# The modulation's products on VectorE, one weight slab at a time, with the matrix engine left only the sums over partitions

**Profile.** One profiled execution on the slowest core, in us unless ns is written; L12 is line 12 of the kernel. 1 busy time (PEld: TensorE's weight loads), 2 busy tenths in 40 slices (PEclk: granted clock), 3 DMA queues, 4 the chain that ended last, 5 costly groups with the idle time before them and its releaser, 6 DMA issues. The chain is left out here.

```text
span 3502.7 us, 45916 instructions
## 1 busy us (share of the span) xinstructions
PE 3187.5 (91%) x19092; PEld 2586.3 (74%) x19092; DVE 1855.9 (53%) x3108; ACT 1480.5 (42%) x2404; POOL 0.2 (0%) x4
## 2 busy tenths in 40 slices
PE   7899987699997998999998799999988999978899
PEld 5789976588995666777774367777746788855799
DVE  5648766355865655423357743343464434366655
ACT  5446555154655443313243533232464323253544
POOL 0000000000000000000000000000000000000000
PEclk9999989999998999999999899999999999989899
DMA  6565553256553213444431134444243233231365
GB/s 218 169 206 168 178 159 113 73 175 198 175 168 110 65 61 97 128 137 132 133 96 36 54 114 135 130 134 131 76 145 115 90 96 97 78 95 37 118 184 156
DMA packets 281727, 436.19 MB, mean 125 GB/s; under 512 B 14672, under 2 KB 125520, under 8 KB 281520
## 3 DMA queue, kind: packets, MB, share of 16 engines
q1 hardware_dynamic: 278912, 428.80, 39.6%
q10 hardware_dynamic: 2608, 4.46, 0.4%
HBM read 432.16 MB, written 1.05 MB: 124 GB/s over the span
## 5 line engine op out<-in xcount | busy, mean ns | idle before, releaser
L1736 DVE TENSOR_TENSOR wlo_t<-raw_t,whi_t 128x1024 fp32r<-128x1024 f32 (+2 forms) x640 | 753.0, 1187 | 1190.7 <-ACT whi_t L1086 1190.2
L1086 ACT ACTIVATE whi_t<-raw_t 128x1024 fp32r<-128x1024 f32 (+2 forms) x640 | 652.3, 1027 | 1235.8 <-PE bank L661 1170.9
L659 PE MATMUL bank<-xn_hi,whi_t 128*128 128x256 f32 (+1 forms) x2720 | 923.9, 340 | 85.4 <-DVE wlo_t L1736 29.8
L661 PE MATMUL bank<-xn_hi,wlo_t 128*128 128x256 f32 (+1 forms) x2720 | 904.8, 333 | 0.0
L660 PE MATMUL bank<-xn_lo,whi_t 128*128 128x256 f32 (+1 forms) x2720 | 904.7, 333 | 0.0
L659 PEld LDWEIGHTS bank<-xn_hi,whi_t 128*128 128x128 f32 x2720 | 524.7, 193 | 174.7 <-issue 61.9
L660 PEld LDWEIGHTS bank<-xn_lo,whi_t 128*128 128x128 f32 x2720 | 525.3, 193 | 48.5 <-issue 2.2
L661 PEld LDWEIGHTS bank<-xn_hi,wlo_t 128*128 128x128 f32 x2720 | 524.3, 193 | 49.2
L659 PE MATMUL bank<-mlp_hi,whi_t 128*128 128x512 f32 (+1 forms) x1024 | 375.4, 367 | 0.0
L661 PE MATMUL bank<-mlp_hi,wlo_t 128*128 128x512 f32 (+1 forms) x1024 | 371.5, 363 | 0.0
L660 PE MATMUL bank<-mlp_lo,whi_t 128*128 128x512 f32 (+1 forms) x1024 | 371.4, 363 | 0.0
(11 more groups left out here) (407 smaller groups left out, 4181.6 us busy)
## 6 DMA issues: line engine op xcount, KB each, us to landing
bg_t<-in_w_mod SPq DMA_DIRECT2D x192, 512.0 KB, 3.8
raw_t<-in_w_mlp_in SPq DMA_DIRECT2D x128, 512.0 KB, 3.7
raw_t<-in_w_mlp_out SPq DMA_DIRECT2D x128, 512.0 KB, 4.2
raw_t<-in_ffn_w_up SPq DMA_DIRECT2D x80, 512.0 KB, 4.4
raw_t<-in_gla_w_in SPq DMA_DIRECT2D x48, 512.0 KB, 3.8
raw_t<-in_ffn_w_down SPq DMA_DIRECT2D x44, 512.0 KB, 4.7
raw_t<-in_xattn_wkv SPq DMA_DIRECT2D x32, 512.0 KB, 4.5
raw_t<-in_od_w_in SPq DMA_DIRECT2D x24, 512.0 KB, 3.9
```

The source lines that it names most:

```text
L659: nc.tensor.matmul(out, hi[:, kk - k0, col], x_hi, start=start, stop=False)
L661: ins = nc.tensor.matmul(out, lo[:, kk - k0, col], x_hi, start=False, stop=stop)
L1086: nc.scalar.activation(k.pair[s % NPAIR][0][:, 0:size], k.raw[s % NRAW][:, 0:size], ACT.Copy).then_inc(*k.w_hi.up(s))
L1736: nc.vector.tensor_tensor(lo, k.raw[s % NRAW][:, 0:size], hi.bitcast(F32), ALU.subtract).then_inc(*k.w_lo.up(s))
```

**Starting point.**

- median of three runs: 3501.92 us (3501.22 to 3509.1)
- profiled execution, its own time: 3504.32 us
- its span in the trace: 3502.7 us
- TensorE matmuls busy: 3187.5 us (91%), 19092 instructions
- VectorE busy: 1855.9 us (53%), 3108 instructions
- ScalarE busy: 1480.5 us (42%), 2404 instructions
- mean granted TensorE clock: 0.959 of full speed
- `w_mod` transfers: 192 of 512 KB, median 3.8 us from issue to landing

**Task.**

```python
def first_block(x, mem, ...):
    for layer in range(2):
        h = h + mix                      # attention and pooling, or gating and delta rule
        h = h + memory_cross_attention(rmsnorm(h, ...), mem_n, ...)
        h = h + conv_ffn(rmsnorm(h, ...), ...)
...
    mod_l = (silu_c @ w_mod[i] + b_mod[i])[:, None, :]      # silu_c: 1 x 1024, w_mod[i]: 1024 x 6144
    mod_c = (silu_cc @ w_mod[i] + b_mod[i])[None, None, :]
    sh1_l, sc1_l, gt1_l, sh2_l, sc2_l, gt2_l = jnp.split(mod_l, 6, axis=-1)
    sh1_c, sc1_c, gt1_c, sh2_c, sc2_c, gt2_c = jnp.split(mod_c, 6, axis=-1)
```

**Patch.** The modulation is taken by whole vectors (24 groups of 1,024 columns, 8 steps of 128 rows each, 192 steps of 512 KB as before). In a step VectorE multiplies the 128 x 1,024 slab by the row's factor and adds it to an accumulator, once for each of the two samples. After eight steps TensorE sums the two accumulators over the partitions with four products of 512 columns, whose stationary matrix `pick` puts vector r of a batch into row r. Three vectors share one bank, one copy by ScalarE, one batch of four transposes, and three additions of the bias. The steps have new places: slabs and a few attention and delta steps of the first stack, and slabs of the first three MLPs; a step's buffer is now freed by VectorE. The calls that named a number of steps (`fill(2, ...)`) become `modulate(...)` at the same places, with the number taken from a plan.

```diff
-MOD_GROUPS = [(layer, g) for layer in range(LAYERS2) for g in range(6 * D // BG_N)]
-MOD_STEPS = KD // BG_K
+MOD_STEPS, MOD_BATCH = KD, 3
+MOD_ABOVE = 22016
+MOD_BATCHES = 6 * LAYERS2 // MOD_BATCH
...
-        self.beside = {s for s, (p, _, _, _) in self.slab.items()
-                       if p.name in ("w_mlp_in", "w_mlp_out") and p.index < LAYERS2 - 1 and s % 2 == 0}
+        self.mod_steps, self.places, self.mod_due = self.modulation_steps(), [], {}
+        self.beside = {at[1] for at in self.mod_steps if at[0] == "slab"}
...
-        bg_t = tile(ctx, "bg_t", BG_K * BG_N * NBG)
-        self.modrow = tiles(ctx, "modrow", 2, BG_N)
+        bg_t = tile(ctx, "bg_t", BG_N * NBG)
+        self.modrow = tile(ctx, "modrow", BG_N // 2)
...
-        self.bg = [bg_t[:, i * BG_K * BG_N:(i + 1) * BG_K * BG_N].rearrange("p (k n) -> p k n", k=BG_K)
-                   for i in range(NBG)]
+        self.bg = [bg_t[:, i * BG_N:(i + 1) * BG_N] for i in range(NBG)]
...
+        tile(st, "below", MOD_ABOVE)
+        self.mod_acc = tiles(st, "mod_acc", 2, BG_N)
+        st.close()
...
+    def modulation_steps(self):
+
+        by_product, steps = {}, {}
+        for s, (p, _, _, _) in self.slab.items():
+            by_product.setdefault((p.name, p.index), []).append(s)
+        for layer in range(2):
+            for i, s in enumerate(by_product["xattn_wq", layer]):
+                steps["slab", s] = 1 - i % 2
+            for i in (2, 4, 6, 8):
+                steps[("x", layer), i] = 1
+            for s in by_product["xattn_wo", layer]:
+                steps["slab", s] = 0
+            for i, s in enumerate(by_product["ffn_w_up", layer]):
+                if i in (8, 16, 24, 32):
+                    steps["slab", s] = 1
+            for i, s in enumerate(by_product["ffn_w_down", layer]):
+                steps["slab", s] = int(i % 2 == 0 and i < 16)
+        for n in range(2):
+            for li in range(1, 5):
+                steps["delta", n, li] = 1
+        for layer in range(LAYERS2 - 1):
+            slabs = sorted(by_product["w_mlp_in", layer] + by_product["w_mlp_out", layer])
+            for i, s in enumerate(slabs):
+                steps["slab", s] = int(i % 10 < 8 and i < 60)
+        assert sum(steps.values()) == 6 * LAYERS2 * MOD_STEPS
+        return steps
+
+    def plan_modulation(self):
+
+
+        step = summed = turned = added = 0
+        for at in self.places:
+            groups, before = step // MOD_STEPS, (summed, turned)
+            end = step + self.mod_steps.get(at, 0)
+            sums = range(summed, groups)
+            summed = groups
+            turns = range(turned, before[0] // MOD_BATCH)
+            turned = before[0] // MOD_BATCH
+            adds = range(added, before[1])
+            added = before[1]
+            rows = range(before[0] // MOD_BATCH, summed // MOD_BATCH)
+            if at[0] == "mod":
+                turns, adds = range(turns.start, summed // MOD_BATCH), range(adds.start, summed // MOD_BATCH)
+                turned = added = summed // MOD_BATCH
+                assert added > 2 * at[1] + (at[2] > 3), at
+            self.mod_due[at] = dict(steps=range(step, end), sums=sums, rows=rows, turns=turns, adds=adds)
+            step = end
+        assert added == MOD_BATCHES
...
-    def fill(n, at, through=False):
-
-        ended = len(mod["done"])
-        for _ in range(n):
-            while mod["turned"] < ended:
-                turn_mod()
-            if mod["step"] == len(MOD_GROUPS) * MOD_STEPS:
-                break
-            i = mod["step"]
-            g, part = divmod(i, MOD_STEPS)
-            k.order.append(("mod", i))
-            if part == 0 and g:
-                pe.wait_ge(*k.mod_act.at(("rows", g - 1)))
-            pe.wait_ge(*k.bg_in[i % NBG].at(i))
-            pe.wait_ge(*k.evac_dve.at("silu_c"))
-            for j in range(BG_K):
-                ins = nc.tensor.matmul(k.mod_bank[32 * j:32 * j + 32, 0:BG_N], k.silu_c[:, BG_K * part + j, :],
-                                       k.bg[i % NBG][:, j, :], start=(part == 0), stop=(part == MOD_STEPS - 1))
-            ins.then_inc(*k.mod_sum.up(("step", i), *([("group", g)] if part == MOD_STEPS - 1 else [])))
-            mod["step"] += 1
-            if part == MOD_STEPS - 1:
-                mod["done"].append(g)
-                if not through:
-                    break
-        k.mod_at[at] = (len(mod["done"]), mod["turned"])
-
-    def turn_mod():
-        g = mod["done"][mod["turned"]]
-        pe.wait_ge(*k.mod_act.at(("rows", g)))
-        bank = take(("mod", g))
-        for j in range(BG_N // P):
-            ins = nc.tensor.transpose(bank[:, j * P:(j + 1) * P], k.modrow[:, g % 2, j * P:(j + 1) * P], k.ident)
-        ins.then_inc(*k.mod_sum.up(("turned", g)))
-        mod["turned"] += 1
-
-    def finish_modulation(layer, parts):
-        due = sum(l < layer or (l == layer and g * BG_N < parts * D) for l, g in MOD_GROUPS)
-        fill(max(0, due * MOD_STEPS - mod["step"]), ("mod", layer, parts), True)
-        while mod["turned"] < min(due, len(mod["done"])):
-            turn_mod()
-        k.mod_at["turned", layer, parts] = (len(mod["done"]), mod["turned"])
+    def modulate(at):
+
+        if not k.mod_due:
+            k.places.append(at)
+            return
+        due = k.mod_due[at]
+        k.order.extend(("mod", i) for i in due["steps"])
+        if at[0] != "mod":
+            for b in due["turns"]:
+                turn_rows_of(b)
+        for g in due["sums"]:
+            r = g % MOD_BATCH
+            if r == 0 and g:
+                pe.wait_ge(*k.mod_act.at(("rows", g // MOD_BATCH - 1)))
+            pe.wait_ge(*k.mod_dve.at(("step", MOD_STEPS * g + MOD_STEPS - 1)))
+            for part in range(4):
+                half, sample = divmod(part, 2)
+                ins = nc.tensor.matmul(k.mod_bank[32 * part:32 * part + 32, :], k.con("pick", 32 - r, 32),
+                                       k.mod_acc[:, sample, half * 512:(half + 1) * 512], start=(r == 0),
+                                       stop=(r == MOD_BATCH - 1))
+            ins.then_inc(*k.mod_sum.up(("sum", g)))
+        if at[0] == "mod":
+            for b in due["turns"]:
+                turn_rows_of(b)
+
+    def turn_rows_of(b):
+        pe.wait_ge(*k.mod_act.at(("rows", b)))
+        bank = take(("mod", b))
+        for j in range(4):
+            ins = nc.tensor.transpose(bank[:, j * P:(j + 1) * P], k.modrow[:, j * P:(j + 1) * P], k.ident)
+        ins.then_inc(*k.mod_sum.up(("turned", b)))
...
             if s in k.beside:
-                fill(1, ("slab", s))
+                modulate(("slab", s))
...
-        done, _ = k.mod_known.get(at, (0, 0))
-        while copied[0] < done:
-            g = copied[0]
-            act.wait_ge(*k.mod_sum.at(("group", g)))
-            if g >= 2:
-                act.wait_ge(*k.mod_sum.at(("turned", g - 2)))
-            nc.scalar.activation(k.modrow[:, g % 2, :], k.mod_bank[:, 0:BG_N], ACT.Copy).then_inc(
-                *k.mod_act.up(("rows", g)))
-            copied[0] += 1
+        for b in k.mod_due.get(at, {}).get("rows", ()):
+            act.wait_ge(*k.mod_sum.at(("sum", MOD_BATCH * b + MOD_BATCH - 1)))
+            if b:
+                act.wait_ge(*k.mod_sum.at(("turned", b - 1)))
+            nc.scalar.activation(k.modrow, k.mod_bank, ACT.Copy).then_inc(*k.mod_act.up(("rows", b)))
...
-    def mod_add(at):
-
-        _, turned = k.mod_known.get(at, (0, 0))
-        while added[0] < turned:
-            g = added[0]
-            layer, i = MOD_GROUPS[g]
-            n, count = i * BG_N // P, BG_N // P
-            dve.wait_ge(*k.mod_sum.at(("turned", g)))
-            bias = k.vec("b_mod", layer * 6 * KD + n, count).unsqueeze(2).to_broadcast([P, count, 2])
-            parts = k.banks.of(("mod", g))[:, 0:BG_N].rearrange("p (n q r) -> p n r q", n=count, q=BG_K)[:, :, 0:2, :]
-            out = k.mod_v[:, layer, n:n + count, :]
-            nc.vector.tensor_reduce(out, parts, AX_X, ALU.add).then_inc(*k.mod_dve.up())
-            k.banks.give(("mod", g), k.mod_dve.now())
-            dve.wait_ge(*k.mod_dve.now())
-            nc.vector.tensor_tensor(out, out, bias, ALU.add).then_inc(*k.mod_dve.up(("mod", g)))
-            added[0] += 1
+    def mod_biased(b):
+
+        dve.wait_ge(*k.mod_sum.at(("turned", b)))
+        bank = k.banks.of(("mod", b)).rearrange("p (n h s r) -> p h n s r", n=4, h=2, s=2)
+        for r in range(MOD_BATCH):
+            layer, which = divmod(MOD_BATCH * b + r, 6)
+            bias = k.vec("b_mod", (layer * 6 + which) * KD, KD).rearrange("p (h n) -> p h n", h=2)
+            out = k.mod_v[:, layer, which * KD:(which + 1) * KD, :].rearrange("p (h n) s -> p h n s", h=2)
+            ins = nc.vector.tensor_tensor(out, bank[:, :, :, :, r], bias.unsqueeze(3).to_broadcast([P, 2, 4, 2]), ALU.add)
+        ins.then_inc(*k.mod_dve.up(("mod", b)))
+        k.banks.give(("mod", b), k.mod_dve.now())
+
+    def modulate(at):
+
```

(142 more changed lines are left out.)

**Estimate beforehand.** TensorE was taken as the bound where most of the change acts: 79 and 57 us gained, 31 and 7 us added, net 98; 3502 - 98 + 20 (VectorE's passes) - 10 (finishing passes, lighter start) = about 3414 us, 8 in 10 between 3375 and 3465.

**Effect.** The edit cost 0.78% of the run time.

The changed kernel took 3531.94 us (median of four runs, 3530.31 to 3532.53) beside 3503.3 us of the kernel before: a ratio of 1.0078 (95% interval 1.0061 to 1.0096), 0.8% slower. The forecast was 3414 us, with a range that ended at 3465.

The account below looks back on a forecast made before the run.

Parts of the forecast that it names:

- VectorE's passes in the first stack: First stack's 48 steps: sums wait for their vector's last step and steps sit in short chains; 20 us charged.
- the filler's cost in the MLPs: Saturated MLP slices: 79 us of removed TensorE matmuls and transposes come off the path in full.
- the filler outside the MLPs: Outside the saturated MLP slices: two thirds of 86 us removed, 57 us, counted as gain; the rest filled waits.
- the passes hidden: Beside MLP slabs: three quarters of about 480 us of VectorE passes cost nothing, at some 80% load with a step.
- such a wait: First stack: sums must wait for their vector's last step, as a 256-token slab lasts about 3 us; within 20 us.
- The sum over removed and added matmuls: On TensorE: 165 us of matmuls and transposes removed, 31 us of sums and 7 us of transposes added.
- the length of a pass: On VectorE: each of 384 passes over 1,024 columns takes 1.25 us, about 480 us in all.
- The count of tenths: Digits of the matmuls' place in the profile: they add to 75, of which 36 lie in saturated MLP slices.
- The strongest way to the other side: VectorE's queue: 2.5 us steps delay subtractions or evictions at most of 192 places, 173 us, about 3567 us; slower 0.05.

**Why the prediction was wrong.**

**What decided the outcome.** The changed kernel took 3531.9 us, 28.6 us more than the one before, where 88 us less were forecast (3414 us). The sums over partitions were put one slab too early in the MLPs. With them a slab later, and nothing else changed, the kernel took 3487.8 us, and was 0.4% faster than the one before instead of 0.8% slower. The second cause is the lost filler: TensorE's clock fell in the delta rule, which took 19 us longer; unread products at the old places took 11.5 us of that back in the stage, 8.3 us of the whole. With both cures the kernel took 3477.5 us, 25 us faster than before and still 63 us above the forecast. For what is left the runs show two terms of the sum that were too favourable: VectorE's passes in the first stack (37 us, where 20 were charged) and the filler's cost in the MLPs (60 us by the trace, where 79 were counted). The rest probably lies in the filler outside the MLPs, counted as 57 us of gain; no run divides it further.

**The step that failed first: 20 us for everything that VectorE's passes do to others.** The prediction charged these 20 us for the first stack alone. In the MLPs it held the passes hidden, at no cost, because VectorE would be some 80% busy beside a slab with a step. Over layer 0's MLP, where three slabs in four have one, it was 66% busy (252.2 of 383.5 us), and still late, because a share says nothing on when a given pass ends. The trace of the changed kernel shows it. VectorE around the end of the first vector of layer 0's MLP (start us, us, what):

```profile
1457.13 1.23 DVE L2618 TENSOR_TENSOR mlpt<-mlpt 128x1024 f32<-128x1024 f32 x1 [2.16 <-ACT mlpt L1707]
1458.28 1.22 DVE L2622 TENSOR_TENSOR mlp_lo<-mlpt,mlp_hi 128x1024 fp32r<-128x1024 f32 x1
1459.41 1.22 DVE L1777 TENSOR_TENSOR wlo_t<-raw_t,whi_t 128x1024 fp32r<-128x1024 f32 x1
1460.55 2.47 DVE L1810 SCALAR_TENSOR_TENSOR mod_acc<-bg_t,silu_c,mod_acc 128x1024 f32<-128x1024 f32 x2
```
and TensorE at that time:

```profile
1458.39 0.39 PE L708 MATMUL bank<-xn_hi,wlo_t 128*128 128x512 f32 x1
1463.07 1.93 PE L660 MATMUL bank<-mod_acc,con_t 128*32 128x512 f32 x8 [4.29 <-DVE mod_acc L1810]
1464.93 0.80 PE L706 MATMUL bank<-xn_hi,whi_t 128*128 128x512 f32 x1
1465.53 0.63 PE L707 MATMUL bank<-xn_lo,whi_t 128*128 128x512 f32 x1
```
VectorE squares and splits an evicted pair, cuts the next slab, and only then makes the eighth step, which ends near 1463.0. TensorE stands at the sum from 1458.8 on, although nothing holds back the next slab's products, which start right behind it. It waits 4.3 us, then takes 1.93 us for a sum that elsewhere takes 1.07, and the products behind it last 0.80 and 0.63 in place of 0.39 us, at half clock. Each MLP has three such waits, 4.3, 1.7 and 5.5 us: 11.5 us bare, 14.7 to 15.4 us measured when they went. The granted clock fell to half around the waits of 4.3 and 5.5 us, and not around that of 1.7 us. The prediction had named such a wait, but for the first stack only, where the slabs are short.

The Trainium skill, "TensorE: Matmul & The Clock Gate", section "HAM oscillation — how this bites in real kernels", says that long waits between bursts of matmuls put the clock to half, at a price beyond the wait. The trace of the MLPs agrees: the sum's 1.93 us beside 1.07, and 3 to 4 us an MLP on top of the waits. What it says of long waits doesn't cover the delta rule below, where waits of 0.7 to 1.5 us stand in the levels and the clock fell too.

**In the first stack the same term was too small as well.** With seven of eight passes narrowed to 8 columns the kernel took 3467.0 us, 65 us less than the changed one: 17 us of it in the feed-forward stages and 19 us in the memory attentions, where steps of 2.5 us stand in a chain. Bare waits in front of sums are some 10 us of it, 2.0 us in each memory attention and 3.1 us in each feed-forward stage. How the rest divides into half clock and queueing was not separated.

**The second step that failed: two thirds of the filler outside the MLPs as gain on the path.** The sum put 57 us on it, for 86 us of filler and its transposes. It took the filler for work that either lies on the path or fills a wait for nothing. In fact it also kept the clock up. One group shows it, the products of the delta rule's inverse (96 records; busy us, mean ns of one | idle before). Kernel before:

```profile
L812 PE MATMUL bank<-Xm,TT 128*128 128x128 f32 x96 | 15.7, 313 | 8.2 <-ACT Xm L1346 8.2
```
Changed kernel:

```profile
L859 PE MATMUL bank<-Xm,TT 128*128 128x128 f32 x96 | 23.6, 424 | 8.2 <-ACT Xm L1388 8.2
```
Changed kernel, with unread products in the delta rule:

```profile
L865 PE MATMUL bank<-Xm,TT 128*128 128x128 f32 x96 | 17.0, 332 | 9.0 <-ACT Xm L1394 9.0
```
The kernel before, with a filler of 8 columns:

```profile
L813 PE MATMUL bank<-Xm,TT 128*128 128x128 f32 x96 | 18.7, 356 | 8.2 <-ACT Xm L1347 8.2
```
The same products, after the same wait for ScalarE (8.2 us in three of the four), last 15.7, 23.6, 17.0 and 18.7 us. They depend on nothing of the modulation. What differs is the clock, as one level shows; first the kernel before, at full clock (start us, us, what):

```profile
618.11 1.16 PE L812 MATMUL bank<-Xm,TT 128*128 128x128 f32 x8 [0.69 <-ACT Xm L1346]
```
then the changed one, where the granted clock was 0.5 while they ran:

```profile
636.96 2.08 PE L859 MATMUL bank<-Xm,TT 128*128 128x128 f32 x8 [0.69 <-ACT Xm L1388]
```
A level took 5.3 us before and 6.9 us after, and 1.5 us of the difference are these products and the eight behind them. In the whole stage half clock was granted for 24 us before and 68 us after. The kernel before with its filler narrowed to 8 columns measures the whole step: 78 us of filler matmuls taken, nothing given to VectorE, and the time fell by 14 us, from 3502.9 to 3488.6. The first two MLPs gained 23.8 us for 27 us of matmuls. All other stages had 51 us of matmuls less and gained nothing: from one trace to the other they took 7.4 us longer together, the delta rule alone 13.1 us. So the 57 us were counted as if matmuls in these stretches had no second use.

**What was right.** The sum over removed and added matmuls (165 us against 38; measured 164.9 against 38.6), the length of a pass (1.25 us; measured 1.28, and 0.75 for the first of each vector, which only multiplies), and the full gain in the saturated MLPs, once the waits are gone: there the first two take 22 us less than before and the third 5.5 us more, 38 us net. The prediction's figures imply 79 us less the 28 us of 18 of the 24 sums and their share of transposes, some 50 us. The count of tenths was misread: the digits of the slices that lie in the first two MLPs or touch them sum to 30, not to 36. Cut at the stages, filler and transposes took 28.7 us in each of the two and 3 us in the third, 60 us in place of 79; less 28 us that makes 32 us. Grouped attention, freed of steps, won 12.5 us for the 33 us of filler and transposes that it had held.

The strongest way to the other side was told as a step in front of a subtraction or an eviction at most of the 192 places. In the MLPs that isn't what happened: moving the sums alone, 18 of them, gave 45 us back. Nor was it so in the delta rule, whose stage took 157 us with seven of eight passes narrowed, beside 155 us with all of them full.

**What to carry to other kernels.**

When work moves to an engine that is idle on average, look at the first instruction that waits for its result: place that consumer by the time at which the producer's queue ends the last piece, not by program order, and give it slack where nothing needs the result soon; here one slab, some 5.5 us, was only just enough. And before small matmuls between dependent ones are removed, look at the granted clock of the stretch: there they may be what keeps the rest of the chain at full clock, so price them with one run in which they are merely made narrow.

**What was not expected of the hardware.**

In the levels of the delta rule's inverse TensorE is never idle for long in the changed kernel: the waits are 0.7 to 1.5 us each, with bursts of 1 to 4 us between. Still the clock fell to half in level after level (at 630, 637 and 644 us, for three that follow one another), and the whole stage had 68 of 155 us at half clock. Four side-by-side products of 256 columns (0.64 us) a level took the stage to 143.8 us and 44 us of half clock. With the filler of the kernel before at 8 columns in place of 256, the stage took 149.4 us with 58 us of half clock, beside 136.3 us with 24 at the full width.

A side-by-side product of 8 columns (0.19 us mean, 45.1 us busy for 1520 records) costs over a third of one of 256 columns (124.5 us for 1536), so narrowing a product is no way to make it free.
